# A hybrid encoder: attention taken in pairs of heads, spread over feed-forward places

## The chip, the cores and the metric

The kernel runs on one core of a Trainium2 chip. The metric is the device time of one execution in microseconds (us); shown is the median of three.

## The reference

Two sequences of 512 tokens go through two layers (D = 1024). A layer, cut to what matters:

```python
proj = rms_norm(x) @ w_in                      # all head groups read one projection
attn = axial_gqa_attention(...)                # 8 query heads on 2 key/value heads, HD = 64
gla = gla_mixer(...); mls = mlstm_mixer(...)   # 4 heads each, both directions, in chunks
x = x + concat([attn, gla, mls]) @ w_out
g, u = split(centred_dwconv(rms_norm(x) @ w_up), 2)
return x + (silu(g) * u) @ w_down              # D_FF = 2816

# axial_gqa_attention, after RMSNorm and RoPE of q and k:
p = softmax(q @ k.T * HD ** -0.5)              # query heads 0-3 use kv head 0, 4-7 kv head 1
o = p @ v
```

## The kernel before

A *run* n = 0 to 3 is one sequence in one layer. Weights come as units of 128x1024 (L352), ScalarE (ACT) takes the high part (L860), GpSimd (POOL) the low part (L387), and every large product is three fp32r matmuls (L393 to L395) on TensorE (PE) with 512 or 256 columns.

PE, ACT and VectorE (DVE) each have the same generators: `feed_forward(n)` and `head_groups(n + 1)`, which is attention, linear attention (GLA), mLSTM and `gather`. At each yield of the feed-forward one *place* of the heads is issued (`next(others, None)`), so the order is fixed by hand and the same for all three engines, and each engine works in order. A pair of feed-forward tiles has 16 places (the first 12): three for each up projection (`g`, `v`, then both for the next tile) and, behind the first two, four for the down projection, whose eight outputs use two banks in turn that DVE frees (L1575). Between up and down DVE does the convolution (L1493, L1496) on what ACT began (`init_g` L958, `init_v` L966). Run 0's heads have no feed-forward over them: its 40 attention places run alone (`ATT_PLACES`), the next 56 lie under `project_tokens(1)`, the rest runs alone again. In run 2's feed-forward, before pair 8 (after 124 places), the eight output projections of run 3 are put in; they wait for all of run 3's `gather`.

Attention of a run has 5 places in which q and k of a 128-token tile are split into high and low halves side by side (`qd`, `kd`; ACT L1060, DVE L1594, L1597), transposed by PE (12 of 128x128 a tile, L569) and copied to `qs`, `ks`; then 35 places for 32 (head, tile) pieces in a pipeline: scores by two matmuls over 128 rows (L585, L586), negated row maximum on DVE (L1611), exponential and row sum on ACT (L1082), four transposes of `prob` (L608), the copy `pT` by DVE and ACT in turn (L1625, L1104), four fp32 matmuls with V, each in two halves (L599), and the scaled copy out by DVE (L1617). Among the first places are the GLA gate inputs (L547, bank 7, one after another with ACT's L1053); at places 8 to 22 come ACT's and DVE's gate operations (absolute value, minimum, exponential, logarithm, difference, scans L1641), at fixed steps of each direction.

mLSTM begins with row scans on DVE and table functions on ACT; PE enters after seven places with the transposes of `ri` and `mm_rows` (L749), for which it waits on `rc_ready`; nine steps of each of four heads follow, six places apart. `gather` transposes attention's output and the two others (8 a tile, L781), and ACT (L1253, L1257) and DVE (L1871, L1875) split them into `hh`, `hl` for the output projection.

## Time and profile before

| | |
|---|---|
| median of three runs | 2963.79 us (2947.03 to 2968.86) |
| profiled execution, its own time | 2949.24 us |
| its span, first to last instruction | 2947.4 us |
| busy: PE, DVE, ACT, POOL | 94%, 58%, 44%, 32% |
| attention alone (run 0) | 173 to 274 us |
| attention under a feed-forward (runs 1, 2, 3) | 576 to 726, 1282 to 1433, 1989 to 2140 us |
| mLSTM and gathering of run 2 | 1536 to 1669 us |

PE is the busy engine; the others have time to spare. A busy PE is a matmul in flight, so a share near one does not mean that nothing stands between two of them. What the heads cost has to be read stage by stage: alone in run 0, and between the feed-forward's matmuls in runs 1 to 3. The granted clock of TensorE (PEclk) has two levels, 1.00 for 2.4 GHz and 0.50 for 1.2 GHz.

### The profile page before, as it was taken

The page shows a single profiled execution, that of the slowest core. Times are in us where ns is not written, and L with a number is a line of the kernel's source. Part 1 is how long each engine was busy: PE and PEld are TensorE (multiplying, and loading weights), DVE is VectorE, ACT ScalarE, POOL GpSimd, SP SyncE. Part 2 cuts the span into 40 slices and gives each one's busy share as a digit, 9 for nine tenths or more (in the row PEclk, how much of TensorE's full clock was granted, in tenths as well). Part 3 has the DMA queues.
Part 4 walks back from the last instruction along what each step waited for, and adds up shares of the span by engine and source line. Part 5 has one row for each costly group of instructions (what it writes and reads, how often), then busy time and mean ns, then how long its engine had stood idle before and what let it go on. Part 6 is the DMA issues. An engine that isn't in the chain of part 4 may idle for free.

```text
span 2947.4 us, 39998 instructions
## 1 busy us (share of the span) xinstructions
PE 2765.7 (94%) x16208; PEld 2332.7 (79%) x16208; DVE 1697.1 (58%) x2664; ACT 1283.5 (44%) x1941; POOL 943.6 (32%) x392
## 2 busy tenths in 40 slices
PE   6978988899989999999998999999998999899998
PEld 6967877678768788978877888987876888688887
DVE  4556545666766545447667655445776655554544
ACT  3344342466455324256446433326545543333332
POOL 2410213322222443432232344441232334344442
PEclk9989978899999999999999999999998999999999
DMA  4210104211112323221121323231121132232322
GB/s 151 93 47 1 64 29 148 75 39 63 59 62 72 110 97 117 95 68 51 58 68 61 100 93 115 91 104 50 44 72 63 65 108 88 77 121 100 100 93 72
DMA packets 71487, 234.92 MB, mean 80 GB/s; under 512 B 7672, under 2 KB 9848, under 8 KB 71176
## 3 DMA queue, kind: packets, MB, share of 16 engines
q1 hardware_dynamic: 63824, 216.83, 21.6%
q10 hardware_dynamic: 7480, 15.53, 1.7%
q8 instruction: 129, 2.11, 0.3%
q14 instruction: 54, 0.44, 0.1%
HBM read 220.80 MB, written 8.39 MB: 78 GB/s over the span
## 4 chain that ended last, share of the span: by engine, by line
PE 77%; DVE 11%; ACT 7%; issue 3%; DMA 0%; POOL 0%; ACTq 0%; SPq 0%; DVEq 0%
PE ps L393 21%; PE ps L395 20%; PE ps L394 20%; PE ps L599 4%; PE ps L739 3%; PE ps L608 2%; ACT accv L966 1%; PE ps L653 1%; ACT whi L860 1%; PE ps L569 1%; DVE sqsum L1362 1%; PE ps L585 1%; DVE accv L1493 1%; DVE accv L1496 1%; PE ps L586 1%
## 5 line engine op out<-in xcount | busy, mean ns | idle before, releaser
L387 POOL TENSOR_TENSOR wlo<-raw,whi 128x1024 fp32r<-128x1024 f32 x388 | 943.4, 2442 | 1978.1 <-ACT whi L860 1978.1
L393 PE MATMUL ps<-hh,wlo 128*128 128x512 f32 x1952 | 791.2, 405 | 20.8 <-DVE accv L1496 8.4
L395 PE MATMUL ps<-hh,whi 128*128 128x512 f32 x1952 | 772.5, 396 | 0.0
L394 PE MATMUL ps<-hl,whi 128*128 128x512 f32 x1952 | 771.1, 395 | 0.0
L393 PEld LDWEIGHTS ps<-hh,wlo 128*128 128x128 f32 x1952 | 371.4, 190 | 103.4 <-issue 24.1
L860 ACT ACTIVATE whi<-raw 128x1024 fp32r<-128x1024 f32 x388 | 399.0, 1050 | 120.0 <-PE ps L395 84.7
L395 PEld LDWEIGHTS ps<-hh,whi 128*128 128x128 f32 x1952 | 372.3, 191 | 81.5
L394 PEld LDWEIGHTS ps<-hl,whi 128*128 128x128 f32 x1952 | 372.3, 191 | 76.0 <-issue 3.1
L1575 DVE TENSOR_TENSOR x<-x,ps 128x512 f32<-128x512 f32 x352 | 236.8, 685 | 171.0 <-PE ps L395 170.8
L393 PE MATMUL ps<-acth,wlo 128*128 128x512 f32 x704 | 288.7, 410 | 40.3 <-DVE x L1575 24.3
L394 PE MATMUL ps<-actl,whi 128*128 128x512 f32 x704 | 280.8, 399 | 0.0
L395 PE MATMUL ps<-acth,whi 128*128 128x512 f32 x704 | 280.7, 399 | 0.0
L393 PE MATMUL ps<-whi,hl 128*128 128x256 f32 x896 | 261.7, 292 | 5.3 <-DVE hl L1388 4.5
L977 ACT ACTIVATE acth<-accv 128x512 fp32r<-128x512 f32 x88 | 55.6, 632 | 466.8 <-PE ps L395 348.1
L394 PE MATMUL ps<-wlo,hh 128*128 128x256 f32 x896 | 256.6, 286 | 0.0
L395 PE MATMUL ps<-whi,hh 128*128 128x256 f32 x896 | 256.4, 286 | 0.0
L393 PEld LDWEIGHTS ps<-acth,wlo 128*128 128x128 f32 x704 | 136.5, 194 | 81.4 <-DVE x L1575 35.8
L393 PEld LDWEIGHTS ps<-whi,hl 128*128 128x128 f32 x896 | 174.8, 195 | 11.5 <-issue 4.6
L1493 DVE SCALAR_TENSOR_TENSOR accv<-ps,convs,accv 128x511 f32<-128x511 f32 x88 | 65.8, 748 | 199.1 <-ACT accv L966 198.8
L394 PEld LDWEIGHTS ps<-wlo,hh 128*128 128x128 f32 x896 | 175.3, 196 | 1.2 <-issue 0.7
L395 PEld LDWEIGHTS ps<-whi,hh 128*128 128x128 f32 x896 | 175.0, 195 | 0.0
L599 PEld LDWEIGHTS ps<-tokA,pT 128*128 128x128 f32 x1024 | 134.0, 195 | 35.0 <-ACT pT L1104 15.3
(230 smaller groups left out, 3705.4 us busy)
## 6 DMA issues: line engine op xcount, KB each, us to landing
raw<-d_w_ffn SPq DMA_DIRECT2D x264, 512.0 KB, 3.2
raw<-d_w_units SPq DMA_DIRECT2D x124, 512.0 KB, 3.2
d_x_out<-x SPq DMA_DIRECT2D x32, 256.0 KB, 4.2
x<-d_x_in ACTq DMA_DIRECT2D x2, 2048.0 KB, 10.7
x<-d_x_out ACTq DMA_DIRECT2D x2, 2048.0 KB, 10.3
x<-d_x_in SPq DMA_DIRECT2D x8, 256.0 KB, 5.1
x<-d_x_in SPq DMA_DIRECT2D x1, 2048.0 KB, 11.3
mR<-d_sel ACTq DMA_DIRECT2D x4, 400.0 KB
```

The costliest lines, as they stand in the source:

```text
L387: pool.tensor_tensor(wlo[:, u % SPLIT, :, :], raw[:, u % RAW, :].rearrange("p (k c) -> p k c", k=KT), whi[:, u % SPLIT, :, :].bitcast(F32) ...
L393: pe.matmul(out, stat[1], mov[0], start=first, stop=False)
L394: pe.matmul(out, stat[0], mov[1], start=False, stop=False)
L395: return pe.matmul(out, stat[0], mov[0], start=False, stop=last)
L569: tr = pe.transpose(ps[:, 4 + b, i * P:(i + 1) * P], src.rearrange("p r d -> p (r d)").bitcast(F32), ident[:])
L599: mm = pe.matmul(ps[:, 7, v % 8 * HD:(v % 8 + 1) * HD], pT[:, v % 2, kt, :], tokA[:, kt, c0:c0 + HD], start=(kt == 0), stop=(kt == SB - 1))
L608: tr = pe.transpose(ps[:, 6, kt * P:(kt + 1) * P], prob[:, v % 2, kt * P:(kt + 1) * P], ident[:])
L739: mm = pe.matmul(ps[:, 6 + d, j * (HD + 1):(j + 1) * (HD + 1)], Dts[h % 2][:, i, dt_cols(d, i, j * P, (j + 1) * P)], vaug[:, i, h, :], sta ...
L860: act.activation(whi[:, n % SPLIT, :, :], raw[:, n % RAW, :].rearrange("p (k c) -> p k c", k=KT), ACT.Copy).then_inc(hi_ready, 1)
L977: act.activation(acth[:, j % 2, :], accv[:], ACT.Copy).then_inc(acth_ready, 1)
L1493: dve.scalar_tensor_tensor(acc[:, 1:SEQ], ps[:, bank, 0:SEQ - 1], cw[:, taps:taps + 1], acc[:, 1:SEQ], ALU.mult, ALU.add).then_inc(half, 1)
L1575: dve.tensor_tensor(x[s][:, o, :], x[s][:, o, :], ps[:, 2 + o % 2, :], ALU.add).then_inc(d_added, 1)
```

## The change

Attention works on 16 pairs of a run: query head j with kv head 0 and head j + 4 with kv head 1, whose 64 rows each lie in the two halves of the partitions (the columns of w_in and the rows of w_out are put in that order on the host).

- q and k are transposed straight from `tokA` (5 transposes a tile), and split afterwards (ACT high, DVE low, both from PSUM). The gate inputs 0 to 2 come in these five places.
- A pair has six score matmuls over 64 rows (low parts of q and k with high ones, then high with high; the two heads in turn), one row maximum of two banks, two exponentials, a scaling of `prob` by DVE ahead of the transposes, eight transposes into the pair's own banks, one copy each by ACT and DVE, eight fp32 matmuls with V (64 columns each, two heads side by side) whose output is already transposed, and one copy out.
- Pairs 0 to 7 have three places each, the others two: `PAIR_PLACES` 42, attention 47 places. `prob` has one buffer a head, so an exponential waits for the transposes of the pair before; the scores of a pair wait for the copy out of the pair two before.
- The gate operations stand at the places of `GATE_AT`, at other ones than PE's steps.
- mLSTM: PE enters after ten places, ACT and DVE have three empty places at the same point. `gather` has 4 transposes a tile in place of 8; attention's part is read from `tokA`. Waits on `mix_psum` become waits on `mixl_ready`.

The core of the diff (of attention the lines after the change, without the removed ones, which are described above):

```diff
-N_ATT = AH * SB
-
-GATE_STEPS = 8
+N_PAIR = AH // KVH
+N_ATT = N_PAIR * SB
+
+GATE_AT = {"abs": (2, 14), "min": (4, 16), "exp": (5, 15), "ln": (6, 17), "sub": (7, 19), "scan": ((10, 13), (22, 25))}
 
 KV_HALF = NCH // 2
 
 ML_PERIOD = 6
 ML_STEPS = 9
 
-ATT_PLACES = SB + 1 + N_ATT + 3
+PAIR_AT = [3 * p if p <= N_ATT // 2 else 2 * p + N_ATT // 2 for p in range(N_ATT + 1)]
+PAIR_PLACES = PAIR_AT[-1] + 2
+ATT_PLACES = SB + 1 + PAIR_PLACES
...
+        def pair_at(i):
+            return max(p for p, at in enumerate(PAIR_AT) if at <= i)
+        def pair_of(p):
+            j, qt = divmod(p, SB)
+            return j, qt, 4 + p % 2 * 2
 
...
@@ tensor: attention
+                    if t < SB:
+                        bank = 4 + t % 2 * 2
+                        pe.wait_ge(rot_ready, n * SB + t + 1)
+                        if t >= 2:
+                            pe.wait_ge(qkT_lo, 2 * (n * SB + t - 1))
+                        for j in range(N_PAIR):
+                            tr = pe.transpose(ps[:, bank, j * P:(j + 1) * P], tokA[:, t, j * P:(j + 1) * P], ident[:])
+                        tr.then_inc(qkT_psum, 1)
+                        if t:
+                            pe.wait_ge(qkT_lo, 2 * (n * SB + t))
+                        pe.transpose(ps[:, 5, 0:P], tokA[:, t, AK:AK + P], ident[:]).then_inc(qkT_psum, 1)
+                    if t >= 2:
+                        gate_inputs(t - 2)
                     yield
                 b0 = n * N_ATT
+                for i in range(PAIR_PLACES):
+                    if i == 0:
+                        gate_inputs(3)
+                    p = pair_at(i)
+                    if i == PAIR_AT[p] and p < N_ATT:
+                        j, qt, bank = pair_of(p)
+                        if p == 0:
+                            pe.wait_ge(qkT_lo, 2 * (n + 1) * SB)
+                        elif p == 1:
                             pe.wait_ge(z_taken, 4 * n + 4)
+                        else:
+                            pe.wait_ge(ao_done, b0 + p - 1)
+                        for a, b in ((0, 1), (1, 0), (0, 0)):
+                            for g in range(KVH):
+                                rows = slice(g * HD, (g + 1) * HD)
+                                mm = pe.matmul(ps[:, bank + g, :], qs[rows, a, j, qt * P:(qt + 1) * P], ks[rows, b, :],
+                                               start=(a < b), stop=(a == b))
+                        mm.then_inc(sc_ready, 1)
+                    if i == PAIR_AT[p] and p:
+                        j, qt, bank = pair_of(p - 1)
+                        for g in range(KVH):
+                            pe.wait_ge(prob_scaled, KVH * (b0 + p - 1) + g + 1)
+                            for kt in range(SB):
+                                tr = pe.transpose(ps[:, bank + g, kt * P:(kt + 1) * P], prob[:, g, kt * P:(kt + 1) * P],
+                                                  ident[:])
+                            tr.then_inc(pT_psum, 1)
+                    if i == PAIR_AT[p] + 1 and p:
+                        j, qt, bank = pair_of(p - 1)
+                        pe.wait_ge(pT_act, b0 + p)
+                        pe.wait_ge(pT_dve, b0 + p)
                         for kt in range(SB):
+                            for g in range(KVH):
+                                rows = slice(g * HD, (g + 1) * HD)
+                                mm = pe.matmul(ps[rows, bank, 0:P], tokA[:, kt, AV + g * HD:AV + (g + 1) * HD],
+                                               pT[:, g, kt, :], start=(kt == 0), stop=(kt == SB - 1))
                         mm.then_inc(ao_psum, 1)
                     yield
 
...
@@ tensor: mlstm, gather
-                for _ in range(7):
+                for _ in range(10):
...
+                    for i in range(4):
+                        tr = pe.transpose(ps[:, 4 + tt, i * P:(i + 1) * P],
+                                          (gg, co)[i // 2][:, tt, i % 2 * P:(i % 2 + 1) * P], ident[:])
+                    tr.then_inc(mix_psum, 1)
...
@@ scalar: attention
+                        bank = 4 + t % 2 * 2
+                        tok = slice(t * P, (t + 1) * P)
+                        act.wait_ge(qkT_psum, 2 * (n * SB + t) + 1)
+                        act.activation(qs[:, 0, :, tok], ps[:, bank, :].rearrange("p (j t) -> p j t", j=N_PAIR),
+                                       ACT.Copy).then_inc(qkT_hi, 1)
+                        act.wait_ge(qkT_psum, 2 * (n * SB + t) + 2)
+                        act.activation(ks[:, 0, tok], ps[:, 5, 0:P], ACT.Copy).then_inc(qkT_hi, 1)
+                    if t >= 2:
+                        take_gate(t - 2)
                     yield
                 b0 = n * N_ATT
+                for i in range(PAIR_PLACES):
+                    p = pair_at(i)
+                    if i == PAIR_AT[p] + 1 and p < N_ATT:
+                        j, qt, bank = pair_of(p)
+                        act.wait_ge(nmx_ready, b0 + p + 1)
+                        if p:
+                            act.wait_ge(pT_psum, KVH * (b0 + p))
+                        for g in range(KVH):
+                            act.activation(prob[:, g, :], ps[:, bank + g, :], ACT.Exp, bias=nmx[:, p, g:g + 1],
+                                           accum_out=rsum[:, p, g:g + 1]).then_inc(prob_ready, 1)
+                    if i == 0:
+                        take_gate(3)
                     for d in range(2):
+                        if i == GATE_AT["abs"][d]:
                             act.wait_ge(z_taken, 4 * n + 4)
                             if d == 1:
                                 act.wait_ge(la_ready, 2 * n + 1)
                             act.activation(e0[:], G[:, d, :, :], ACT.Abs).then_inc(z_abs, 1)
+                        elif i == GATE_AT["exp"][d]:
                             act.wait_ge(z_abs, 4 * n + 2 * d + 1)
                             act.activation(e0[:], e0[:], ACT.Exp, scale=-1.0).then_inc(z_abs, 1)
+                        elif i == GATE_AT["ln"][d]:
                             act.wait_ge(z_abs, 4 * n + 2 * d + 2)
                             act.activation(e0[:], e0[:], ACT.Ln, bias=ones[:, 0:1]).then_inc(ln_ready, 1)
+                    if i == PAIR_AT[p] and p:
+                        j, qt, bank = pair_of(p - 1)
+                        act.wait_ge(pT_psum, KVH * (b0 + p - 1) + 1)
+                        if p >= 2:
+                            act.wait_ge(ao_psum, b0 + p - 1)
+                        act.activation(pT[:, 0, :, :].rearrange("p k q -> p (k q)"), ps[:, bank, :], ACT.Copy)\
+                           .then_inc(pT_act, 1)
                     yield
 
...
@@ scalar: mlstm, gather
-                yield
+                for _ in range(4):
+                    yield
...
+                    act.activation(hh[s][:, 0:4, tok], tokA[:, tt, 0:AH * HD].rearrange("p (i t) -> p i t", i=4),
+                                   ACT.Copy).then_inc(mixh_ready, 1)
+                    act.wait_ge(mix_psum, n * SB + tt + 1)
...
+                    act.wait_ge(mixl_ready, 3 * SB)
...
@@ vector: attention
+                        bank = 4 + t % 2 * 2
+                        tok = slice(t * P, (t + 1) * P)
+                        dve.wait_ge(qkT_hi, 2 * (n * SB + t) + 1)
+                        dve.tensor_tensor(qs[:, 1, :, tok], ps[:, bank, :].rearrange("p (j t) -> p j t", j=N_PAIR),
+                                          qs[:, 0, :, tok].bitcast(F32), ALU.subtract).then_inc(qkT_lo, 1)
+                        dve.wait_ge(qkT_hi, 2 * (n * SB + t) + 2)
+                        dve.tensor_tensor(ks[:, 1, tok], ps[:, 5, 0:P], ks[:, 0, tok].bitcast(F32),
+                                          ALU.subtract).then_inc(qkT_lo, 1)
                     yield
                 b0 = n * N_ATT
+                for i in range(PAIR_PLACES):
+                    p = pair_at(i)
+                    if i == PAIR_AT[p] and p < N_ATT:
+                        j, qt, bank = pair_of(p)
+                        dve.wait_ge(sc_ready, b0 + p + 1)
+                        dve.tensor_reduce(nmx[:, p, :], ps[:, bank:bank + KVH, :], AX_X, ALU.max, negate=True)\
                            .then_inc(nmx_ready, 1)
+                    if p < N_ATT and i == PAIR_AT[p + 1] - 1:
+                        dve.wait_ge(prob_ready, KVH * (b0 + p + 1))
+                        link(dve.reciprocal(rinvp[:, p, :], rsum[:, p, :]))
+                        for g in range(KVH):
+                            dve.tensor_scalar(prob[:, g, :], prob[:, g, :], rinvp[:, p, g:g + 1], None, ALU.mult)\
+                               .then_inc(prob_scaled, 1)
+                    if i == PAIR_AT[p] and p:
+                        j, qt, bank = pair_of(p - 1)
+                        dve.wait_ge(pT_psum, KVH * (b0 + p))
+                        if p >= 2:
+                            dve.wait_ge(ao_psum, b0 + p - 1)
+                        dve.tensor_copy(pT[:, 1, :, :].rearrange("p k q -> p (k q)"), ps[:, bank + 1, :])\
+                           .then_inc(pT_dve, 1)
+                    if i == PAIR_AT[p] + 1 and p:
+                        j, qt, bank = pair_of(p - 1)
+                        dve.wait_ge(ao_psum, b0 + p)
+                        dve.tensor_copy(tokA[:, qt, j * P:(j + 1) * P], ps[:, bank, 0:P]).then_inc(ao_done, 1)
                     for d in range(2):
+                        if i == GATE_AT["min"][d]:
                             dve.wait_ge(z_abs, 4 * n + 2 * d + 1)
                             link(dve.tensor_scalar(G[:, d, :, :], G[:, d, :, :], 0.0, None, ALU.min))
+                        elif i == GATE_AT["sub"][d]:
                             dve.wait_ge(ln_ready, 2 * n + d + 1)
                             dve.tensor_tensor(G[:, d, :, :], G[:, d, :, :], e0[:], ALU.subtract).then_inc(la_ready, 1)
                             dve.wait_ge(la_ready, 2 * n + d + 1)
+                        elif i in GATE_AT["scan"][d]:
+                            g = G[:, d, GATE_AT["scan"][d].index(i), :]
                             g = g if d == 0 else g[:, ::-1]
                             dve.tensor_tensor_scan(g, cmask[:], g, 0.0, ALU.mult, ALU.add).then_inc(cum_ready, 1)
                     yield
...
@@ vector: gather
+                    dve.tensor_tensor(hl[s][:, 0:4, tok], tokA[:, tt, 0:AH * HD].rearrange("p (i t) -> p i t", i=4),
                                       hh[s][:, 0:4, tok].bitcast(F32), ALU.subtract).then_inc(mixl_ready, 1)
```

## Rows read from the trace of the kernel before

**Rows 1.** Busy us of each engine in one stretch (instructions), clock, DMA: attention of run 2.

```profile
1282.00:1433.00 151.00, 146.80 (x842) 124.85 (x843) 97.98 (x177) 91.78 (x150) 34.28 (x14) 0.98 0.15 50
```

**Rows 2.** List of waits, attention of run 2: us in total, times, longest us.

```profile
PE ps L585 <- ACT prob L1082: 2.7, 1, 2.7
PE ps L569 <- DVE kd L1597: 2.1, 1, 2.1
```

**Rows 3.** List of waits, mLSTM and gathering of run 2, same columns.

```profile
PE ps L393 <- DVE x L1575: 6.4, 2, 4.0
PE ps L393 <- DVE accv L1496: 2.8, 1, 2.8
PE ps L749 <- DVE ri L1816: 2.6, 1, 2.6
PE ps L393 <- DVE accg L1496: 1.5, 1, 1.5
```

**Rows 4.** Timeline (start us, us, engine, line): first score matmul of run 0.

```profile
187.11 1.14 PE L585 MATMUL ps<-ks,qs 128*128 128x512 f32 x1
```

**Rows 5.** Timeline: end of run 0's attention, first matmul of the stage behind.

```profile
274.17 0.56 PE L393 MATMUL ps<-whi,hl 128*128 128x256 f32 x1
```

**Rows 6.** Timeline: one period of attention in run 0.

```profile
227.62 0.60 PE L608 MATMUL ps<-ident,prob 128*128 128x128 f32 x4
...
228.27 0.69 DVE L1625 COPY pT<-ps 128x512 f32<-128x512 f32 x1 [0.16 <-PE ps L608]
...
228.33 0.69 ACT L1082 ACTIVATE prob<-ps,nmx 128x512 f32<-128x512 f32 x1
...
229.95 0.61 PE L608 MATMUL ps<-ident,prob 128*128 128x128 f32 x4
```

**Rows 7.** Timeline of PE: one head's place in run 2.

```profile
1341.72 0.39 PE L585 MATMUL ps<-ks,qs 128*128 128x512 f32 x1
1341.95 0.39 PE L586 MATMUL ps<-ks,qs 128*128 128x512 f32 x1
1342.18 1.00 PE L599 MATMUL ps<-tokA,pT 128*128 128x64 f32 x8
1343.02 0.61 PE L608 MATMUL ps<-ident,prob 128*128 128x128 f32 x4
1343.38 0.49 PE L393 MATMUL ps<-hh,wlo 128*128 128x512 f32 x1
1343.70 0.40 PE L394 MATMUL ps<-hl,whi 128*128 128x512 f32 x1
```

**Rows 8.** Timeline of PE: a burst of 64-row tiles between feed-forward matmuls, run 2.

```profile
1465.65 0.39 PE L395 MATMUL ps<-acth,whi 128*128 128x512 f32 x1
1465.97 0.71 PE L644 MATMUL ps<-qhat,khat 64*128 64x128 f32 x8
1466.62 0.50 PE L393 MATMUL ps<-acth,wlo 128*128 128x512 f32 x1
1466.95 0.39 PE L394 MATMUL ps<-actl,whi 128*128 128x512 f32 x1
```

**Rows 9.** Groups by line, DVE, 173 to 275 us: busy us, mean ns, idle before.

```profile
L1611 DVE TENSOR_REDUCE nmx<-ps 128x1 f32<-128x512 f32 x32 | 22.0, 688 | 11.6 <-PE ps L586 11.0
...
L1641 DVE TENSOR_TENSOR_SCAN G<-cmask,G 128x512 f32<-128x512 f32 x4 | 4.9, 1224 | 0.1
...
L1636 DVE TENSOR_TENSOR G<-G,e 128x1024 f32<-128x1024 f32 x2 | 2.4, 1224 | 0.1
...
L1633 DVE TENSOR_SCALAR G<-G 128x1024 f32<-128x1024 f32 x2 | 1.4, 694 | 0.1
```

**Rows 10.** Groups by line, whole span: gathering.

```profile
L1875 DVE SCALAR_TENSOR_TENSOR hl<-ps,vec,hh 128x256 fp32r<-128x256 f32 x32 | 14.0, 478 | 1.2 <-ACT hh L1257 0.8
```

**Rows 11.** Busy times and PEclk: run 0's attention, run 0's mLSTM.

```profile
187.80:239.00 51.20, 42.15 (x270) 31.08 (x269) 32.32 (x73) 35.06 (x65) 0.00 (x0) 1.00 0.00 1
...
409.70:454.10 44.40, 30.72 (x121) 26.05 (x120) 18.93 (x41) 10.97 (x25) 0.00 (x0) 0.50 0.09 23
```

More of the change, by code:

```diff
@@ L1835, in mlstm @@
                 dve.wait_ge(gla_done, n + 1)
-                yield
+                for _ in range(4):
+                    yield
                 for t in range(ML_PERIOD * (MH - 1) + ML_STEPS):
@@ L2012, in layouts @@
         small[:, :, 64 + 32 * d:64 + 32 * d + MH] = w_in[:, :, CG + (2 + d) * MH:CG + (3 + d) * MH]
+    by_pair = np.arange(ATTN).reshape(KVH, N_PAIR, HD).transpose(1, 0, 2).reshape(ATTN)
+    w_in = np.concatenate([w_in[:, :, by_pair], w_in[:, :, ATTN:]], axis=2)
     cols = [c + o for c in TOK_COLS for o in (0, P)] + FEAT_COLS
```

173 lines of the change are left out of this document (18 added, 155 removed).

## The prediction

> **What bounds the kernel now.** I read the page first: TensorE (PE) is the busiest engine in all its slices. Then the busy times by stage: in the attention of run 2, which is laid between the feed-forward matmuls of run 1, PE is busy 146.8 of 151 us while VectorE (DVE) and ScalarE (ACT) have a third of the time free [rows 1]. So in runs 1 to 3 a change is worth what it takes from PE's own work and from PE's waits, and nothing that only DVE or ACT saves. PE's waits stand in the list of waits: 2.7 and 2.1 us in attention [rows 2], and in the mLSTM part 6.4, 2.8 and 2.6 us [rows 3]. Attention of run 0 is another case: it runs alone, with its first scores at 187.1 us and its end at 274.2 [rows 4, 5] and nothing under it, and there a head costs what its chain over three engines costs. One period, transposes to transposes, is 2.33 us [rows 6], while PE needs 1.75 us for the same head.
>
> **PE's work in runs 1 to 3.** A head before takes PE from 1341.72 to 1343.38, and the next feed-forward matmul follows 0.32 us later where 0.23 is usual [rows 7]: 1.75 us a head, 3.50 a pair. Of it a 512-column score matmul is 0.23, a transpose 0.11, a half of an attention-times-V matmul 0.11.
> A pair after has six score matmuls on 64 rows each, two at a time on the two halves of the rows; 8 transposes as before; and 16 halves of AV matmuls on 64 columns each, again two at a time, now 128 columns long. Whether two such tiles run together is shown by the 64-row matmuls of the linear attention: eight of them take 0.71 us from first start to last end [rows 8], where eight in sequence at 0.11 and a tail would take over 1.0. So scores are 3 x 0.23 = 0.69, transposes 8 x 0.11 = 0.88, AV 8 x 0.11 = 0.88.
> The change of the array's shape has a price in the same rows: from the usual end of the matmul before (1465.65 + 0.23) to the usual start of the second one after (1466.95 - 0.23) are 0.84 us, of which four steps of 0.11, as long as a transpose of the same 128 columns, are work; 0.4 us for two changes, 0.2 each. The Trainium skill (TensorEngine Tiling (Array Packing), Key Properties) says that changing the tiling mode drains the engine; the trace agrees with 0.2 us a change. By that rule alone, without the rows, the sum would have a cost with no size.
> A pair has four changes (into the scores, out to the transposes, into AV, out to the feed-forward): 0.80. So 0.69 + 0.88 + 0.88 + 0.80 = 3.25 against 3.50: -0.25 a pair, -4.0 us a run. Bounds: changes free, -17 us a run; no overlap of tiles, +0.69 + 0.88 a pair, +21 us a run. I take the middle one, since rows of this kernel show both the overlap and the price.
> Transposes fall from 48 to 20 before the scores (-3.1 us at 0.11) and from 32 to 16 in the gathering (-1.8). Sum -8.9 us a run, **-27 us** in three. The reordered columns of w_in and rows of w_out are made on the host and cost nothing on the chip.
>
> **PE's waits in attention, runs 1 to 3.** The 2.1 us wait for kd goes: PE transposes tokA itself and no split stands ahead of it. The 2.7 us wait for the exponential of the score two before goes in the first eight pairs, which have three feed-forward places between their scores and their transposes. What may be late next is prob_scaled: after scores(p) come a reduction of two banks (two times 0.69 [rows 9], or less), two exponentials of 0.69 [rows 6], a reciprocal and two scalings. A scaling of 128x512 is not in the trace; its bounds are half and all of the 0.69 us of a scaling twice as long [rows 9], and I take 0.42. That is some 4.5 us plus what ACT and DVE have in hand. PE has between them, in a pair of two places, 2 x 2.1 us of feed-forward, AV and the former transposes, some 7.5 us (a place has nine matmuls of 0.23 in the mean). So I take the two waits whole and nothing in their place, **-15 us** for three runs; bounds -18, and +24 if half a us a pair comes back. DVE gains 32 scalings of prob a run and loses 32 of the outputs, which are shorter; with 53 us free in 151 [rows 1] PE hides them; uncovered they would cost at most 32 x 0.42 = 13.4 us a run. One or two more switches of ACT's table a run, from seven more places, lie under PE in the same way.
>
> **mLSTM and gathering, runs 1 to 3.** Attention has 47 places in place of 40, so linear attention moves by seven; the three places let PE arrive later than rc_ready, and its 2.6 us wait goes. The other waits there (1.5 and 2.8 us for the convolutions, 6.4 in two waits for x [rows 3]) come because DVE, and ACT ahead of it, are late with the feed-forward's own steps. They are not removed but fall elsewhere: the preparation now begins in the value half of an up projection, so the late init_v holds conv_v, and behind it in DVE's order the additions that free the down banks. Their place among the feed-forward's steps can make them longer or shorter, and no row says which; I take the 10.7 us as they are and the 2.6 as gone: -3 us a run, **-9 us**. Bounds: -24, if most of the rest goes as well, and +24, if it grows by as much.
> For run 3 there is a new joint: its 124 places end exactly where the eight output projections of run 3 stand in the feed-forward of run 2. Before there were ten places between. PE then waits for the last two ACT copies and two DVE subtractions (0.48 us each [rows 10]) plus their backlog: **+4 us**, bounds +2 and +8.
> Added waits on mixl_ready: ACT's, before the four DMAs that move tokA_early, holds only these and vaug; PE's first output projection waits for the same count anyway. Those in evacuate are long satisfied. Queues of SP and POOL are not touched.
>
> **Attention of run 0.** Before: first scores at 187.1, next stage at 274.2 [rows 4, 5]. After: the transposes need no split, but the gate inputs 0 to 3 now come one after another through bank 7 (0.9 to 1.8 us on PE, then 0.69 on ACT), so I put the first scores at 181.5. The first pair takes 9.1 us from its scores to its copied output (scores 1.0, reduction 1.3, exponentials 1.5, scaling 1.1, transposes 1.2, copy 0.7, AV 1.2, copy out 0.4, latencies 0.7). Then the chain of a pair, counted from the copy out of the one before last: reciprocal, two scalings and the two-bank reduction keep DVE to 2.3 us; PE's scores and transposes end at 2.15; DVE's copy 0.69 to 3.05; AV 1.2 to 4.25; copy out to 4.64. Two heads before took 4.66. DVE is in this chain everywhere, and the gate operations (4.9 + 2.4 + 1.4 = 8.7 us [rows 9]) lie between two links of it, where before they fell into free time. 181.5 + 9.1 + 15 x 4.64 + 8.7 = 268.9, which is 5 us earlier than before.
> But PE's share falls from 1.75 in 2.33 us to 2.9 in 4.64, and to half in the pairs with a gate operation. At 1.2 GHz PE's steps double and a pair takes 7.3 us. Before, the granted clock was 1.00 over most of this stage, and 0.50 all through the mLSTM of run 0, which also runs alone [rows 11]. Between these two I take seven of the fifteen pairs at the low level: 7 x 2.66 = +18.6. Sum **+13 us**, bounds -6 and +36. Later in run 0, three places of mLSTM fall out of the cover of the token projection (+2) and the gathering is 1 us shorter: **+1**.
>
> **Sum.** -27 - 15 - 9 + 4 + 13 + 1 = -33. The profiled execution took 2949.2 us (span 2947.4), so 2916. The median of the runs is 2963.8 and their lowest 2947.0, so the profiled one is at the fast end; 6 us on top for that gives **2922**, and the change is -33/2949 = -1.1%.
>
> **Rivals.**
> *The clock stays low through all of run 0's attention.* Eight more pairs at 7.3 us: +21, so 2943, within 1%. For it: every row of this kernel in which heads run alone with short steps has the low level [rows 11]; against it: that attention did not before. [...] Chance 0.2.
> *Changes of shape hide.* If the weights of the next shape load under the last matmuls, four changes cost half: -20, and with attention's clock at the high level -19 more: 2885. Against it: the 0.4 us of two changes [rows 8]. Chance 0.12.
> *The pair's chain does not fit its places, slower than before.* Place: PE's transposes behind prob_scaled, with all feed-forward matmuls queued behind them. ACT must leave Silu's table and load Exp's between the scores and the scaling, and DVE, in order, holds its feed-forward work while it waits for the second exponential. Each us a pair costs 16 x 3 = 48 us. From 0.7 us a pair it eats the gain, from 1.3 on it is over 1% slower; at 2 us: 3018. For it: ACT made PE wait 2.7 us once already [rows 2]. Against it: 4.5 us of chain in 7.5. Chance 0.12.
> *The pairing doesn't do what it says:* tiles of fp32r scores, a form that the trace lacks, run one after another. +1.57 us a pair over 48 pairs, +75: 2997. Against it: the 64-row tiles, which do run together [rows 8]. Chance 0.06.
>
> **How the numbers follow.** The forecast has 0.5. A measurement of this kernel tells about 1% from no change. Of the forecast's half 0.36 lies beyond 1% and 0.14 within, as its own range is 2895 to 2950. With the second rival 0.36 + 0.12 and a little of the first: 0.51 faster. The first rival and the forecast's rest: 0.32 the same. The last two: 0.17 slower. The range of 8 in 10 takes in the first two rivals and stops before the last two: 2870 to 2975.
>
> **What would show it.** Score matmuls in pairs that start together and take 0.69 us; 0.2 us lost at each change; first scores of run 0 near 181, its next stage between 268 and 310 by the granted clock; no PE wait for kd or for ri before the mLSTM transposes; a wait of about 4 us before run 3's output projections. Wrong would be: PE waits on prob_scaled in most pairs, or scores 0.23 us apart.

## The result and the profile after

The kernel after takes 2967.2 us (median of 20 runs), the kernel before 2950.5 us in 20 runs beside it; the ratio is 1.005, interval 1.003 to 1.007. By the 1% bound that is no change, on the slow side; the forecast was 2922, 1.1% faster. The time lies in the range of 8 in 10, the sign is wrong. The runs of each kernel fall into two groups some 20 us apart (before 12 at 2942 to 2953 and 8 at 2963 to 2969, after 16 at 2962 to 2971 and 4 at 2986 to 2987), and both profiled executions belong to the lower one.

The profiled executions, 2947.4 us of span before and 2960.7 after, can be cut at the first gate-half activation of each feed-forward (init_g), which gives five stages:

| stage (us) | before | after |
|---|---|---|
| up to feed-forward 0 | 582.2 | 567.6 |
| feed-forward 0, with the heads of run 1 | 706.3 | 711.7 |
| feed-forward 1, with the heads of run 2 | 706.6 | 713.2 |
| feed-forward 2, with the heads and output projections of run 3 | 582.3 | 598.3 |
| feed-forward 3 and the end | 370.0 | 369.9 |

Run 0, which I expected to lose 14, gained 14.6 us: 9.0 up to the end of its attention and 5.6 behind it. Runs 1 to 3, which I expected to gain some 47, lost 28. Run 0 first: the timeline of the kernel after has its first scores and the first matmul of the next stage, which answer to [rows 4, 5], and between them the link on which one pair of two places hands over to the next (columns as there).

```profile
178.56 1.81 PE L601 MATMUL ps<-ks,qs 64*128 64x512 f32 x12
...
236.18 0.88 DVE L1614 TENSOR_SCALAR prob<-prob,rinvp 128x512 f32<-128x512 f32 x2
236.98 0.28 DVE L1626 COPY tokA<-ps 128x128 f32<-128x128 f32 x1
237.32 0.97 PE L601 MATMUL ps<-ks,qs 64*128 64x512 f32 x6 [1.01 <-DVE tokA L1626]
...
242.41 0.97 PE L601 MATMUL ps<-ks,qs 64*128 64x512 f32 x6 [1.01 <-DVE tokA L1626]
...
265.16 0.39 PE L404 MATMUL ps<-whi,hl 128*128 128x256 f32 x1
```

The stage runs from 178.6 to 265.2. A pair of two places takes 5.09 us (237.32 to 242.41), and the scores wait for the copy of an output that DVE does only behind the scaling. The stretch that [rows 11] show before, in the kernel after (busy us of PE, PEld, DVE, ACT, POOL, then the granted clock):

```profile
187.80:239.00 51.20, 32.42 (x283) 23.18 (x284) 36.80 (x66) 27.11 (x54) 0.00 (x0) 0.94 0.01 1
```

PE is busy 32 of 51 us, less than the 42 of before, and still holds 0.94 of the clock. Now a pair under the feed-forward of run 1, timeline of PE after, which answers to [rows 7]:

```profile
1318.46 0.40 PE L406 MATMUL ps<-hh,whi 128*128 128x512 f32 x1
1318.79 1.09 PE L619 MATMUL ps<-pT,tokA 128*64 128x128 f32 x16
...
1320.15 0.39 PE L405 MATMUL ps<-hl,whi 128*128 128x512 f32 x1
...
1323.13 0.39 PE L406 MATMUL ps<-hh,whi 128*128 128x512 f32 x1
1323.44 0.97 PE L601 MATMUL ps<-ks,qs 64*128 64x512 f32 x6
1324.34 1.09 PE L609 MATMUL ps<-ident,prob 128*128 128x128 f32 x8
...
1325.51 0.39 PE L405 MATMUL ps<-actl,whi 128*128 128x512 f32 x1
```

From the usual end of the matmul before (0.23 after its start) to the usual start of the second one after (the first is left out here), AV, the multiplication with V, costs 1.23 us (1318.69 to 1319.92) and scores with transposes 1.92 (1323.36 to 1325.28): 3.15 us a pair, where I had worked out 3.25. So PE's work did fall. What grew is in the list of PE's waits over feed-forward 1 (us in total, times, longest), which answers to [rows 2, 3]:

```profile
PE ps L404 <- DVE x L1575: 15.2, 8, 7.0
PE ps L601 <- DVE tokA L1626: 5.2, 3, 2.0
PE ps L740 <- DVE DtA L1771: 4.8, 1, 4.8
PE ps L640 <- DVE st L1663: 4.4, 2, 2.2
PE ps L787 <- DVE co L1857: 3.8, 1, 3.8
PE ps L609 <- DVE prob L1614: 3.2, 2, 2.1
PE ps L740 <- DVE ks L1750: 1.3, 1, 1.3
```

Before, the first of these was, over the same stage:

```profile
PE ps L393 <- DVE x L1575: 7.4, 5, 4.0
```

All name DVE. The waits for kd, for ACT's exponential, for ri and for accv [rows 2, 3] are gone; in their place stand 8.4 us in attention (tokA, prob) and, behind it, waits of the down projection for x that add up to 15.2 (7.4 before) and three that the list of before doesn't have (DtA, ks, co).

### The profile page after: what moved, and what is told of

Same layout as the page of the kernel before. It is cut to its first block, busy times and chain, and to the rows that moved or that the text cites. A ratio compares the mean times of both kernels' runs of the same rounds, so it can differ in the third digit from the quotient of the medians.

```text
span 2960.7 us, 39444 instructions
## 1 busy us (share of the span) xinstructions
PE 2718.8 (92%) x16160; PEld 2239.2 (76%) x16160; DVE 1723.4 (58%) x2584; ACT 1273.0 (43%) x1915; POOL 944.6 (32%) x392
## 4 chain that ended last, share of the span: by engine, by line
PE 75%; DVE 14%; ACT 7%; issue 3%; POOL 0%; DMA 0%; SPq 0%; ACTq 0%; DVEq 0%
PE ps L404 21%; PE ps L405 20%; PE ps L406 20%; PE ps L750 3%; PE ps L619 2%; PE ps L609 2%; PE ps L601 1%; PE ps L640 1%; DVE prob L1614 1%; DVE x L1575 1%; DVE actl L1512 1%; DVE accv L1496 1%; ACT prob L1084 1%; DVE accv L1493 1%; DVE nmx L1608 1%
## 5 line engine op out<-in xcount | busy, mean ns | idle before, releaser
L404 PE MATMUL ps<-hh,wlo 128*128 128x512 f32 x1952 | 797.2, 408 | 14.4 <-issue 5.7
L404 PEld LDWEIGHTS ps<-hh,wlo 128*128 128x128 f32 x1952 | 375.7, 192 | 107.5 <-issue 25.3
L406 PEld LDWEIGHTS ps<-acth,whi 128*128 128x128 f32 x704 | 136.3, 194 | 30.4
## 6 DMA issues: line engine op xcount, KB each, us to landing
x<-d_x_out ACTq DMA_DIRECT2D x2, 2048.0 KB, 13.2
```

Of the source, the lines that this page charges most:

```text
L404: pe.matmul(out, stat[1], mov[0], start=first, stop=False)
L406: return pe.matmul(out, stat[0], mov[0], start=False, stop=last)
```

## Experiments

Theory A: the change moves everything behind attention by 7 places, and the mLSTM by 10 of the 16 that a feed-forward pair has, and so brings the heavy DVE and ACT steps of linear attention and mLSTM onto the down projection, whose banks DVE frees. Theory B: the pair's own work on DVE makes DVE late, wherever it stands. The two need opposite cures. Later runs add questions on the place's cost.

The table collects the profiles, one execution of each kernel: the stages as above, and for feed-forward 1 (ff 1) PE's busy and idle us and the granted clock, from the row of busy times over that stage, cut at whole us (so the two add up to the stage within 0.9 us). The ratios further down are to runs of before taken beside each kernel; their medians were 2955.2, 2949.9 and 2964.8 us in the three rounds, so times of different rounds are compared by the ratio or by the stages.

| kernel | run 0 ends | ff 0 | ff 1 | ff 2 | PE busy + idle in ff 1 | clock |
|---|---|---|---|---|---|---|
| before | 582.2 | 706.3 | 706.6 | 582.3 | 679.2 + 26.8 | 0.98 |
| after | 567.6 | 711.7 | 713.2 | 598.3 | 673.0 + 40.0 | 0.97 |
| phase_back | 568.9 | 702.3 | 697.8 | 598.7 | 667.0 + 31.0 | 0.99 |
| shift_only | 586.7 | 724.7 | 722.0 | 603.5 | 682.2 + 39.8 | 0.98 |
| mlstm7 | 569.8 | 710.0 | 709.9 | 586.3 | 671.9 + 38.1 | 0.98 |
| two_places | 578.6 | 708.7 | 711.0 | 585.9 | 672.8 + 38.2 | 0.97 |
| three_all | 590.4 | 696.9 | 693.4 | 591.6 | 668.7 + 25.3 | 0.98 |
| offs_3 | 568.4 | 686.9 | 689.8 | 591.5 | 664.3 + 25.7 | 0.99 |
| offs_9 | 572.1 | 715.6 | 685.8 | 590.8 | 659.6 + 25.4 | 1.00 |
| ao_first | 566.0 | 707.6 | 706.6 | 591.6 | 670.4 + 35.6 | 0.98 |
| one_later | 582.8 | 690.7 | 692.9 | 571.2 | 662.7 + 29.3 | 0.99 |
| best | 568.6 | 688.2 | 686.0 | 564.8 | 660.4 + 25.6 | 1.00 |
| no_tables | 567.5 | 707.7 | 709.5 | 595.8 | 672.9 + 37.1 | 0.98 |
| before_48 | 576.0 | 702.8 | 699.7 | 576.1 | 675.7 + 24.3 | 0.99 |

The ends of run 0 differ mostly by the clock of its attention (last section), so kernels are compared by their feed-forward stages.

Where PE's idle time in ff 1 lies tells more than its sum. Cut at the last AV matmul and at the first operation of the mLSTM's preparation (`yf` on DVE), us:

| kernel | attention | linear attention | mLSTM and behind |
|---|---|---|---|
| before | 4.0 | 4.7 | 18.2 |
| after | 8.6 | 9.4 | 21.8 |
| shift_only | 4.0 | 11.5 | 24.3 |
| mlstm7 | 8.5 | 9.4 | 20.1 |
| ao_first | 3.9 | 9.4 | 22.1 |
| one_later | 8.6 | 2.2 | 18.5 |
| before_48 | 4.0 | 2.7 | 17.5 |

So after's 13 us more than before are 4.6, 4.7 and 3.6.

**phase_back**: the old place, with pairs.

```diff
 def head_groups(n):                    # PE, ACT, DVE
     yield from attention(n)
+    for _ in range(9 if n in (1, 2) else 0): yield
     yield from linear_attention(n)
-    for _ in range(10): yield          # PE's mlstm; ACT, DVE: 4 -> 1
+    for _ in range(7 if n in (1, 2) else 10): yield
```

> The kernel after, but in runs 1 and 2 nine empty places stand behind attention and the mLSTM's three added places are gone, so that linear attention, mLSTM and gathering begin 16 places later than before, which is one whole feed-forward pair: they meet the same steps of the feed-forward as before the change. Run 3 stays as after. Theory A (the shift by 7 and 10 places brings the linear attention's and the mLSTM's heavy DVE and ACT places onto the down projection): the PE waits behind attention in runs 1 and 2 fall from about 30 us to the 18 us of before, the feed-forward periods of runs 0 and 1 from 711.7 and 713.2 to about 700, 2943 us in all against 2967 of after. Theory B (the pair's own DVE work makes DVE late, whatever the place): both periods stay at 711 to 714, 2967 us.

Measured 2945.3 us, 0.997 of before (0.994 to 1.000). Both periods fell, by 9.4 and 15.4 us, and the untouched ff 2 stayed. That is theory A's number (2943). The waits of its list that changed, against after:

```profile
PE ps L404 <- DVE x L1579: 11.2, 7, 5.7
PE ps L601 <- DVE tokA L1630: 5.2, 3, 2.0
PE ps L609 <- DVE prob L1618: 3.9, 3, 2.1
PE ps L404 <- DVE accv L1500: 2.8, 1, 2.8
PE ps L760 <- DVE ri L1817: 2.2, 1, 2.2
```

The waits of before for accv and ri are back, those for DtA, ks and co are gone, and the two of attention stay: they belong to the pairs.

**shift_only**: the place of after, with single heads (before, plus 7 empty places behind attention and 3 in the mLSTM).

```diff
     yield from attention(n)
+    for _ in range(7 if n else 0): yield
     yield from linear_attention(n)
-    for _ in range(7): yield           # PE's mlstm; ACT, DVE: 1 -> 4
+    for _ in range(10 if n else 7): yield
```

> The kernel before, heads one by one, with seven empty places behind attention and three in the mLSTM in runs 1 to 3: the shift of the change and nothing else. Run 3 then ends at its 124th place, right before its output projections. Theory A: waits grow by 12 us in each of runs 1 to 3 and the joint of run 3 costs 5 to 9 us: 2951 + 41 = 2992 us; feed-forward periods of runs 0 and 1 at 717 to 719 in place of 706.5. Theory B: nothing but the joint, 2956 to 2960, periods at 706 to 708.

Measured 3012.7 us, 1.019 (1.015 to 1.023), 20 us above theory A's number, the periods longer by 18.4, 15.4 and 21.2 where 12 were expected. Idle of PE in ff 1 grew from 26.8 to 39.8, as in after (40.0), with the same entries behind attention:

```profile
PE ps L393 <- DVE x L1580: 17.6, 9, 7.0
PE ps L729 <- DVE DtA L1779: 4.9, 1, 4.9
PE ps L629 <- DVE st L1671: 4.4, 2, 2.2
PE ps L781 <- DVE co L1865: 3.8, 1, 3.8
```

The loss is the place's, shown without a pair in the kernel: none of it lies in attention, 6.8 us in linear attention and 6.1 from the mLSTM on. Theory B falls as the main cause; its share is the 4.6 us of attention, below.

**mlstm7**: after without the mLSTM's three places (10 to 7 on PE, 4 to 1 on ACT and DVE).

> The kernel after with the three added places of the mLSTM undone, so that mLSTM and gathering come seven places late and not ten, and run 3 has three empty places before its output projections. Theory A with the mLSTM's phase as the larger part: the wait of 7.2 us on accv in the mLSTM's preparation and those on the weighted decays change places; 2950 to 2962 us if the three places were the mistake. Theory A with linear attention as the larger part: 2960 to 2975. Theory C (the joint of run 3 is the loss): three places give DVE's backlog some 6 us of PE work to go away in, so the feed-forward of run 2 falls from 598 to about 590 and the others stay, 2959 us.

Measured 2947.7 us, 0.998 (0.996 to 1.000), below all three theories. Periods 0 and 1 fell by only 1.7 and 3.3; ff 2 fell by 12.0. So the three places do their harm mostly in run 3, and the seven do theirs in runs 1 and 2. In ff 2 PE's idle time fell by 7 us, about what the two waits of the joint in after add up to; the other 5 are busy time, at a clock of 0.96 in place of 0.95. The joint in after, list of waits from 2380 to 2420:

```profile
PE ps L404 <- DVE hl L1872: 4.1, 1, 4.1
PE ps L787 <- DVE co L1857: 3.8, 1, 3.8
```

The first is what I had priced at 4. The second stands in every run of after and goes with the place too.

**two_places**: all pairs in two places, the place behind attention as before.

```diff
-GATE_AT = {"abs": (2, 14), "min": (4, 16), "exp": (5, 15), "ln": (6, 17), "sub": (7, 19), "scan": ((10, 13), (22, 25))}
+GATE_AT = {"abs": (2, 12), "min": (4, 14), "exp": (5, 13), "ln": (6, 16), "sub": (7, 17), "scan": ((9, 11), (19, 21))}
-PAIR_AT = [3 * p if p <= N_ATT // 2 else 2 * p + N_ATT // 2 for p in range(N_ATT + 1)]
-PAIR_PLACES = PAIR_AT[-1] + 2
+PAIR_AT = [2 * p for p in range(N_ATT + 1)]
+PAIR_PLACES = PAIR_AT[-1] + 3          # and the mLSTM's 10, 4 back to 7, 1
```

> The kernel after with every pair in two places and the gate operations moved up into them (scans at 9, 11, 19, 21), attention padded to the 40 places of before and the mLSTM's three places undone: everything behind attention stands as before, and run 3 ends ten places ahead of its output projections. Theory A: the 14.6 us of run 0 stay, runs 1 to 3 gain the 9 us of PE work each, less 2 us each of new waits in attention: 2951 - 14.6 - 21 = 2915 us. Theory B (the pair needs three places, or else PE waits for the scaled probabilities): 0.5 to 1 us a pair comes back, 2935 to 2965 us, with waits on prob in most pairs.

Measured 2961.2 us, 1.002 (0.999 to 1.004). Theory A's 2915 is refuted. Theory B has the time right, but not its sign, waits for prob in most pairs: most of attention's waits are for the copy of an output:

```profile
PE ps L601 <- DVE tokA L1626: 9.3, 6, 2.0
PE ps L609 <- DVE prob L1614: 3.5, 1, 3.5
```

That is 12.8 us of new waits against 9 saved. What makes the copy late is in the DVE timeline of after, in one of its three pairs with this wait:

```profile
1377.26 0.17 DVE L1612 RECIPROCAL rinvp<-rsum 128x2 f32<-128x2 f32 x1 [3.87 <-ACT prob L1084]
1377.46 0.88 DVE L1614 TENSOR_SCALAR prob<-prob,rinvp 128x512 f32<-128x512 f32 x2
1378.26 0.28 DVE L1626 COPY tokA<-ps 128x128 f32<-128x128 f32 x1
```

In a pair of two places the copy of the output before stands behind reciprocal and scaling, and those wait 3.87 us for the exponentials; the scores of the next pair need that bank.

**ao_first**: after, with that copy ahead of the scaling on DVE.

```diff
+if i == PAIR_AT[p] + 1 and p:           # wait ao_psum, copy to tokA
+    ...
 if p < N_ATT and i == PAIR_AT[p + 1] - 1:   # reciprocal, two scalings
     ...
-if i == PAIR_AT[p] + 1 and p:
-    ...
```

> The kernel after, only DVE's order changed: in a pair of two places the copy of the pair's output before goes ahead of the scaling of the probabilities, and not behind it (in a pair of three places it already stands a place ahead). If the scores of the two-place pairs wait for that copy because it stands behind the scaling, which waits for the exponentials, the 5.2 us of waits in run 2 fall below 2 and each of runs 1 to 3 gains 3 to 5 us: 2967 - 12 = 2955 us. If the copy is late because of DVE's feed-forward work ahead of both, nothing changes, 2965 to 2969.

Measured 2947.7 us, 0.999 (0.996 to 1.002); expected 2955. The wait for tokA left the list (attention's idle time is 3.9 us, as before), and the periods fell by 4.1, 6.6 and 6.7, of which 4.3 to 4.6 are idle time. The waits for prob stay at 3.8 us. In run 0 a pair of two places went from 5.09 to 4.45 us.

**three_all**, **offs_3**, **offs_9**: pairs of three places throughout in runs 1 and 2, the mLSTM's places undone, and linear attention begun a chosen number of places after attention (55 places, plus the empty ones).

```diff
+def places(n): return [3 * p for p in range(N_ATT + 1)] if n in (1, 2) else PAIR_AT
...                                      # places(n) for PAIR_AT, the mLSTM's 10, 4 back to 7, 1
     yield from attention(n)
+    for _ in range({1: 1, 2: 1}.get(n, 0)): yield     # three_all
+    for _ in range({1: 0, 2: 3}.get(n, 0)): yield     # offs_3
+    for _ in range({1: 5, 2: 9}.get(n, 0)): yield     # offs_9
     yield from linear_attention(n)
```

> The kernel after with the mLSTM's three added places undone, and in runs 1 and 2 all sixteen pairs in three places with one empty place behind them, so that linear attention begins 56 places after attention, at the step of the feed-forward that it had before (40 and 16). Run 3 keeps eight pairs of three places and eight of two (47 places). If the waits for the copy of a pair's output (5.2 us in three of the pairs of two places in run 2 of after) come from the two places, they go, and each feed-forward period of runs 0 and 1 is some 4 us under that of the phase_back kernel (702.3 and 697.8): 698 and 694, and run 3's part 586 as with seven places: 2917 us in all, ratio to before 0.987. If DVE's load as such makes the pair late (rival), they come back as waits for the scaled probabilities: 702 and 698, 2925 us.

> The same, but linear attention begins 55 places after attention in run 1 and 58 in run 2 (before: 40, that is 56 less one pair of feed-forward steps). Theory A, the place among the feed-forward's steps decides: the period changes by some us in either direction with one or two places, run 1 (55) 695 to 702, run 2 (58) 698 to 708 since it is on the way to the 63 of the change (47 and 16). Theory B, it doesn't: both as with 56.

> The same, but linear attention begins 60 places after attention in run 1 and 64 in run 2. 64 is one place past the change's own place (47 and 16 make 63): theory A expects a period of about 708 there, as in after less the 4 us of the two-place pairs, and 700 to 708 at 60. Theory B: both as with 56, 694 to 698.

Measured 2923.6 (0.989, 0.984 to 0.994), 2913.9 (0.987, 0.982 to 0.992) and 2936.5 us (0.995, 0.992 to 0.998). three_all gave what was expected in its periods (696.9 and 693.4), though run 3's part took 591.6 and not 586. The price of the place can be read off run by run: in run 1, 55 places 686.9, 56 696.9 and 60 715.6; in run 2, 56 693.4, 58 689.8 and 64 685.8. It is neither smooth nor small: 30 us lie between 60 and 64. Of the four expectations of theory A none came: 55 and 58 lie under their ranges and under theory B's 694 to 698, 60 lies above its range, and at 64 I had expected some 708, since after's own place is one less. So the place matters, but its price was not foreseen; the last miss raised the question of the next run.

**one_later** and **before_48**: one place later than after, with pairs (mLSTM's places undone) and with single heads.

```diff
     yield from attention(n)
+    for _ in range(1 if n else 0): yield     # one_later, on mlstm7
+    for _ in range(8 if n else 0): yield     # before_48, on before
     yield from linear_attention(n)
```

> The kernel after with the mLSTM's three added places undone and one empty place behind attention in runs 1 to 3: linear attention begins 48 places after attention, one later than in after. With 64 places, the same step of the feed-forward one pair later, run 2 took 685.8 us; two-place pairs cost some 5 us a run on top. Theory A (the step of the feed-forward decides): periods of runs 0 and 1 at 688 to 694 in place of 710 with 47 places, run 3's part 570 to 580, 2898 to 2915 us. Theory B (the 685.8 came from something else in that kernel, so 47 and 48 are alike): periods 706 to 711, 2948 us.

> The kernel before, heads one by one, with eight empty places behind attention in runs 1 to 3 and the mLSTM as it was: linear attention begins 48 places after attention. It tells what the place alone is worth without pairs. Theory A: as much as it gave the pairs, so 706.5 less some 8 to 14 us: periods 693 to 699, run 3's part 570 to 576, 2915 to 2930 us; the pairs' own worth is then what one_later is below it, 4 to 9 us a run. Theory B: 706, no change, 2950.

Measured 2899.7 (0.981, 0.976 to 0.986) and 2933.6 us (0.993, 0.990 to 0.996). one_later came as theory A had it; before_48 gained less than expected, its periods (702.8 and 699.7) and its time lie above their ranges. One empty place behind attention takes 19.3, 17.0 and 15.1 us off mlstm7's three periods. Of the 17.0 in ff 1, 7.2 are idle time in linear attention, 1.6 idle time from the mLSTM on, and 8.1 busy time of the same 4042 PE instructions, with the clock at 0.99 in place of 0.98. The same place without pairs is the fair test of the pairs; busy us of PE, PEld, DVE, ACT and POOL and granted clock over ff 1, first before_48:

```profile
1279.00:1979.00 700.00, 675.70 (x4054) 571.35 (x4054) 425.61 (x665) 325.35 (x489) 237.22 (x97) 0.99 0.24 81
```

then one_later:

```profile
1274.00:1966.00 692.00, 662.74 (x4038) 544.92 (x4037) 426.78 (x644) 321.34 (x482) 237.35 (x97) 0.99 0.24 82
```

At the same clock PE's work is 13.0 us less, and 5.0 us of it come back as idle time; one_later's row is 0.9 us shorter than its stage, so 12 and 7 are nearer. The three stages differ by 12.1, 6.8 and 4.9 us: pairs are worth some 8 us a run in this layout.

**no_tables**: the longest wait of after, 7.0 us of the down projection from 1552.2 on, goes back to ACT. Timeline of ACT and, last, DVE:

```profile
1547.17 0.64 ACT L1194 ACTIVATE fl<-yf 36x512 f32<-36x512 f32 x1 [1.76 <-DVE yf L1791]
1547.83 1.28 ACT L1195 ACT_TABLE_LOAD   x1
1549.12 0.63 ACT L1195 ACTIVATE fl<-fl 36x512 f32<-36x512 f32 x1
1549.77 1.28 ACT L1196 ACT_TABLE_LOAD   x1
...
1551.81 1.28 ACT L978 ACT_TABLE_LOAD   x1
...
1554.70 1.28 ACT L1203 ACT_TABLE_LOAD   x1
...
1556.21 0.76 ACT L973 ACTIVATE accv<-ps,convs 128x512 f32<-128x512 f32 x1
...
1557.07 0.75 DVE L1493 SCALAR_TENSOR_TENSOR accv<-ps,convs,accv 128x511 f32<-128x511 f32 x1 [4.49 <-ACT accv L973]
...
1558.52 1.27 DVE L1575 TENSOR_TENSOR x<-x,ps 128x512 f32<-128x512 f32 x2
```

The mLSTM's preparation stands ahead of init_v in ACT's order (from 1547.17 to 1556.21, four table loads), DVE waits 4.49 us for init_v, and the additions that free the down banks are queued behind. The Trainium skill (ScalarE: Activation LUTs, What ACT_TABLE_LOAD costs) puts a change of table at 1283 ns and a drain of about 1380 ns with it. The trace has the 1.28 and no drain, since each load starts within 0.02 us of the end of the operation ahead of it, and each operation within 0.02 us of the end of its load.

```diff
-link(act.activation(fl[:], yf[:], ACT.Abs))
+link(act.activation(fl[:], yf[:], (ACT.Identity if n else ACT.Abs)))
...                                      # likewise Exp, Ln, Sqrt, Silu, Sigmoid
```

> The kernel after, but in runs 1 to 3 six ACT operations of the mLSTM's preparation (Abs, Exp, Ln, Sqrt, Silu, Sigmoid) are replaced by Identity, so that ACT has the same operations and does not change its table between them; the gates' functions are left out of the computation with that. If the 7.2 us wait of the down projection (at 1551.8 in after) is ACT's five table loads of 1.28 us ahead of init_v, it falls to 1 to 3 us, the wait a pair of projections later by 1, and the periods of runs 0 and 1 fall by 5 to 9 us, 2967 to about 2948. If DVE's own preparation (2.1 us for yf and eight more operations) holds the additions, the wait stays above 5 and the periods within 3 us.

Measured 2953.8 us, 0.998 (0.996 to 1.000), where after had 1.005. Its waits for x from 1540 to 1560:

```profile
PE ps L404 <- DVE x L1575: 3.6, 2, 1.8
```

The 7.0 us wait is down to 1.8, less by about the length of the four loads (5.1 us), as expected. But a second wait of 1.8 us comes 5 us later, on additions that stand behind two row scans of the preparation on DVE, so about half of the wait is gained, and the periods fell by 4, not by 5 to 9. DVE's own preparation, the rival, has that share. In one_later the same preparation reaches ACT one place earlier against init_v:

```profile
1527.86 1.28 ACT L1197 ACT_TABLE_LOAD   x1
...
1529.81 1.28 ACT L1198 ACT_TABLE_LOAD   x1
...
1532.68 0.76 ACT L975 ACTIVATE accv<-ps,convs 128x512 f32<-128x512 f32 x1
```

Two loads stand ahead of init_v and not four; its longest wait for x is 3.5 us. Still, this wait is the smaller part of what one place does, since 7.2 of the 8.8 us of idle time lie in linear attention. There the same thing happens on DVE alone, without a table load. Timeline of DVE, first after:

```profile
1438.88 1.21 DVE L1653 TENSOR_TENSOR ktil<-qkG,gx 128x1024 f32<-128x1024 f32 x1
...
1442.20 1.27 DVE L1575 TENSOR_TENSOR x<-x,ps 128x512 f32<-128x512 f32 x2
```

then one_later:

```profile
1435.76 1.27 DVE L1579 TENSOR_TENSOR x<-x,ps 128x512 f32<-128x512 f32 x2
1436.95 1.22 DVE L1657 TENSOR_TENSOR ktil<-qkG,gx 128x1024 f32<-128x1024 f32 x1
```

In after, linear attention's `ktil` stands ahead of the convolution and the additions that free the down banks, and PE waits 2.2 us for them; in one_later it stands behind them, and PE waits 1.3. Linear attention's waits for x go from 5.0 to 2.2 us with this, and its two waits for st (4.4 us) go as well, for a reason that was not looked for.

**best**: offs_9's 64 places in runs 1 and 2, one_later's 48 in run 3, with ao_first's order.

> What the runs so far point to, put together: heads in pairs; in runs 1 and 2 all pairs in three places and linear attention 64 places after attention; in run 3 eight pairs of three and eight of two and linear attention after 48; the mLSTM's added places undone; the copy of a pair's output ahead of the scaling in pairs of two places. Theory A: periods 686 and 686, run 3's part 565 to 575, run 0's feed-forward begins at 568: 568 + 686 + 686 + 570 + 370 = 2880, with 5 us either way for stretches at the low clock. Theory B: as three_all, 2915 to 2925.

Measured 2880.9 us, 0.976 (0.971 to 0.982), against 2880 expected; it is the fastest kernel here, 2.4% below before.

## Why the prediction was wrong, step by step

- **PE's work: right.** 3.15 us a pair where I had 3.25, tiles in twos (the two score matmuls of a pair of heads start 0.004 us apart), 0.2 us a change of shape. I had -8.9 us a run; one_later against before_48 gives -12 busy in ff 1. In after only 18 of the forecast 27 us show over the three stages, at a lower clock than before (0.97 for 0.98 in ff 1).
- **Waits in attention: wrong.** I took the old ones as gone (right) and nothing in their place. 8.4 us came back in run 2, so attention's idle time is 8.6 us and not 4.0 as before. The price of the links was right (scalings 0.44 each as 0.88 for two, reduction 1.23); what I missed is DVE's order in pairs of two places, copy behind scaling. I had put that copy right behind AV, and so also 4.64 us for a pair in run 0, where 5.09 was measured; with the copy moved it was 4.45. That is the 5.2 us of tokA; why PE waits 3.2 us for prob was not looked for.
- **mLSTM and gathering: the step that failed.** I priced a change of place at nothing, because no row told its sign: the waits there "as they are", less 2.6 us for ri, -9 us for three runs. The runs with single heads show +18.4, +15.4 and +21.2 us for exactly this shift, 55 us in all (some 4 of them the joint, 21.2 less the mean of the other two), where my upper bound was +24. The mechanism was named in part: late init_v, then conv_v, then the additions that free the down banks is the 7.0 us wait. But in the mLSTM and behind it idle time grew by only 3.6 us in after's ff 1; the same additions are late in linear attention too, behind DVE's own operations, and its waits (4.7 us more in after, 6.8 in shift_only) had no term in my sum at all. Nor had busy time at the low clock (6.2, 2.4 and 5.6 us in shift_only's three stages). With a sign that can't be known, the middle of the bounds was no forecast: the chance belonged in a rival, slower by the place alone.
- **Joint of run 3: right as a wait** (4.1 us against 4), but more hangs on run 3's place than this wait: mlstm7 and the three kernels that share its run 3 give ff 2 at 586 to 592, 7 to 12 us below after. Those four differ by 5 us in the same code, so more than "about 10" can't be said.
- **Attention of run 0: its length right by luck, its clock wrong.** First scores 178.6 (181.5), end 265.2 (268.9 at full clock), so 86.6 us where I had 87.4. Two errors cancel in it: a pair takes 5.09 us and not 4.64, but the pairs with gate operations are longer by only some 4 us in all, and not by 8.7. The 18.6 us for seven pairs at the low clock did not come in this execution. What follows in run 0 is 5.6 us shorter where I had 1 longer; that was not looked into.
- **The 6 us on top** for the runs' median did not come: 20 runs of before have 2950.5, near its profiled 2949.2.
- **Rivals.** The one on the slow side, a chain that doesn't fit its places, holds for the pairs of two places only, and there mostly by the copy. Changes of shape were not hidden, and the pairing does what it says. The first rival, a low clock through all of run 0's attention, exists: it is three_all's profiled execution (below).

As a sum for ff 1 in after: PE's busy time -6.2, idle +13.2, together +7; by the same sum ff 0 +5 and ff 2 +16; run 0 -15.

## What to carry to other kernels

When a change moves one stream of work against another that it is interleaved with, forecast the move first: list the long operations of each engine by place, and look which of them land ahead of the step that frees the other stream's banks. A change that saves work and shifts the rest is measured fairly only beside a kernel with the shift alone and one with the saving alone; here the shift cost more than the pairs saved, and one empty place turned mlstm7's gain of 0.2% into one of 1.9%. Where engines run in program order, a copy that another engine waits for belongs ahead of an operation that itself waits.

## What the hardware showed that was not expected

Run 0's attention runs at different clocks, from one execution to the next. In three_all's profiled execution the stretch of [rows 11] reads:

```profile
187.80:239.00 51.20, 41.79 (x224) 29.76 (x220) 31.50 (x53) 22.89 (x43) 0.00 (x0) 0.50 0.00 1
```

That is the 1.2 GHz level throughout, with the same program text in run 0 as mlstm7, which ended this stage at 267.5 and not at 287.2. The profiled executions of eight kernels have this code in run 0: the stage took from 85.8 us (no_tables, clock 0.96) over 100.5 (one_later, 0.68) to 109.4 (three_all, 0.52). three_all's profiled execution took 2944 us; the other four of the kernel took 2920 to 2924, and after's two groups of runs lie as far apart. That after's four longer runs are this clock is likely but not shown, and what decides it stays open.

A wait can cost more than its length. Behind the 7.0 us wait of after, granted clock in the next 7 us:

```profile
1559.00:1566.00 7.00, 6.64 (x21) 5.02 (x21) 6.87 (x9) 3.61 (x4) 1.35 (x1) 0.72 0.22 75
```

From after to best PE's idle time in ff 1 falls by 14.4 us and its busy time, for 4041 and 4042 instructions, by 12.6, with the clock at 0.97 and 1.00. before_48 against before points the same way: idle 2.5 us less, busy some 4 less at 0.99 for 0.98, though nothing but the place differs. three_all and best have the same idle time in ff 1 (25.3 and 25.6 us) and the same 4042 PE instructions; three_all's longest waits are 5.7 and 4.0 us, best's 3.5 and 2.7, and PE is busy 668 us at 0.98 in the one and 660 at 1.00 in the other. So many short waits seem to come cheaper than a few long ones of the same sum. It is not a rule: in after the clock also fell behind a wait of 2.2 us (1442.9), and in best it held behind the one of 3.5.
